# HGRN stage: the state products move behind a slot's first projection, and the gated output moves ahead of the state recurrence

## The diff under test

In slots with u > 0 `pe_h_U` no longer opens the slot. Where gate projections come first (u = 1, 2, and slot 38) it stands after the first of them; in the other slots it stands after hq. On VectorE `dve_h_mix` of unit n-2 now comes before `dve_h_S` of unit n-1. No instruction is added, removed or resized, and no buffer changes.

```diff
@@ pe_h
                 pe_g(e, n)
                 if n == 11:
                     pe_gt(e)
-                if u:
-                    pe_h_U(e, n - 1)
                 if u == 0:
...
                 elif u < 4:
-                    for m in t_work(n):
+                    work = t_work(n)
+                    for m in work:
                         pe_h_one(e, "hf", m)
+                        if m == work[0]:
+                            pe_h_U(e, n - 1)
                         pe_h_one(e, "hz", m)
                     if n == 38:
                         pe_m_wide(e, "mz", 0, 0, 1).then_inc(s["mz_p"])
+                        pe_h_U(e, n - 1)
                         pe_m_wide(e, "mz", 0, 1, 1).then_inc(s["mz_p"])
                     pe_h_hq(e, n)
+                    if not work and n != 38:
+                        pe_h_U(e, n - 1)
                     pe_h_hi(e, n)
                 else:
                     pe_h_hq(e, n)
+                    pe_h_U(e, n - 1)
                     pe_h_hi(e, n)
@@ dve_h
                 h, u, tok0, T, sample = h_unit(n)
+                if n >= 2:
+                    dve_h_mix(e, n - 2)
                 if u:
                     dve_h_S(e, n - 1)
-                if n >= 2:
-                    dve_h_mix(e, n - 2)
```

## The computation

```python
hq, hf, hi, hz, mu, mz, mo, mi, mf = jnp.split(proj, SPLIT_IDX, axis=-1)
f = lb + (1.0 - lb) * jax.nn.sigmoid(hf)
logf = jnp.log(f)
o_h, S_new = _hgrn2(hq, logf, hi, S_h, chunk)
y_h = _head_rms(o_h, hgrn_norm_g) * jax.nn.silu(hz)

def _hgrn2(q, logf, v, S0, chunk):
    k = -jnp.expm1(logf)
    def step(S, inp):
        G = jnp.cumsum(lfc, axis=1)
        ...
        A = jnp.einsum('bthk,btjhk,bjhk->bhtj', qc, decay, kc)
        o_intra = jnp.einsum('bhtj,bjhv->bthv', A, vc)
        o_inter = jnp.einsum('bthk,bhkv->bthv', qc * jnp.exp(G), S)
        kdec = kc * jnp.exp(GL[:, None] - G)
        S_new = jnp.exp(GL)[..., None] * S + jnp.einsum('bjhk,bjhv->bhkv', kdec, vc)
        return S_new, o_intra + o_inter
```

## Where the time went without the edit

| what | us |
|---|---|
| time before, median of 3 runs (lowest 982.74) | 984.39 |
| span of the profiled execution, slowest core (core 7) | 979.5 |
| spans of the 8 cores | 966.2 to 979.5 |
| TensorE busy, matmuls | 845.5 (86%) |
| VectorE busy | 607.9 (62%) |
| ScalarE busy | 519.2 (53%) |
| GpSimd busy | 252.8 (26%) |

### Its profile

The page is one execution under the profiler, slowest core; times in us unless marked ns, Lnnn a source line. Parts: engine busy times, 40 slices in busy tenths (PEclk is TensorE's granted clock), DMA queues, the critical chain, the costliest instruction groups (busy, mean ns, idle before and its releaser), DMA issues.

```text
span 979.5 us, 21204 instructions; the slowest of 8 cores (966.2 to 979.5 us)
## 1 busy us (share of the span) xinstructions
PE 845.5 (86%) x6698; PEld 479.7 (49%) x6698; DVE 607.9 (62%) x1294; ACT 519.2 (53%) x1008; POOL 252.8 (26%) x388
## 2 busy tenths in 40 slices
PE   1378998999999897988996899888997999799996
PEld 1244755555565655654553455544554455344442
DVE  3276677766667767744675666664775566666654
ACT  2276849496876968445554355544553455222221
POOL 2161020404132241324333223320333333301000
PEclk9999999989999999998999999999999999899999
DMA  9997132526454365423345132622352666849643
GB/s 168 222 227 146 25 82 79 113 75 132 91 135 91 97 127 131 119 79 113 89 108 141 48 98 87 152 78 67 97 120 87 122 132 150 194 135 127 211 146 112
DMA packets 80088, 116.40 MB, mean 119 GB/s; under 512 B 6458, under 2 KB 64350, under 8 KB 77936
## 3 DMA queue, kind: packets, MB, share of 16 engines
q1 hardware_dynamic: 69600, 88.29, 31.2%
q0 software_dynamic: 9232, 26.24, 17.2%
q10 hardware_dynamic: 1152, 0.52, 0.2%
HBM read 105.46 MB, written 35.81 MB: 144 GB/s over the span
## 4 chain that ended last, share of the span: by engine, by line
PE 58%; DVE 12%; issue 12%; ACT 7%; POOL 5%; DMA 4%; DVEq 0%; another core or an unknown queue 0%; SPq 0%; ACTq 0%; POOLq 0%
DMA arena<-xp 4%; PE bD L2225 3%; PE bA L2225 3%; PE bA L544 3%; PE bB L2225 3%; PE bC L544 3%; PE bC L2225 3%; PE bD L1501 3%; PE bB L1501 2%; PE bB L544 2%; PE bA L1501 2%; DVE mixT L919 2%; PE bD L544 2%; PE bC L1501 2%; DVE arena L995 2%
## 5 line engine op out<-in xcount | busy, mean ns | idle before, releaser
L1943 DVE SCALAR_TENSOR_TENSOR arena<-arena,gbc,bUT 128x512 f32<-128x512 f32 x64 | 47.5, 742 | 58.9 <-PE bUT L1615 58.8
L1931 DVE SCALAR_TENSOR_TENSOR arena<-arena,gbc,bUT 128x514 f32<-128x514 f32 x60 | 44.8, 747 | 62.6 <-PE bUT L1594 62.5
L1795 ACT ACTIVATE arena<-arena 128x256 bf16<-128x256 f32 x64 | 26.7, 418 | 75.4 <-DVE arena L1936 75.4
L490 POOL TENSOR_TENSOR arena<-arena 64x1024 bf16<-64x1024 bf16 x8 | 15.1, 1884 | 189.5 <-DVE arena L1023 189.5
L1487 POOL TENSOR_TENSOR arena<-arena 128x4 f32<-128x4 f32 (+1 forms) x20 | 18.8, 940 | 137.5 <-DVE arena L1997 134.8
L1457 POOL TENSOR_TENSOR mixT<-arena 128x512 bf16<-128x512 f32 (+1 forms) x40 | 38.6, 986 | 59.7 <-DVE arena L2146 59.6
L995 DVE SCALAR_TENSOR_TENSOR arena<-arena,bUT 128x128 f32<-128x128 f32 x120 | 41.6, 347 | 18.1 <-PE bUT L594 7.6
L808 ACT ACTIVATE arena<-arena 128x128 bf16<-128x128 f32 x128 | 44.7, 396 | 11.2 <-DVE arena L995 8.4
L544 PE MATMUL bC<-hT,wbuf 128*128 128x512 bf16 (+1 forms) x216 | 47.6, 359 | 3.3 <-DVE hT L218 1.6
L544 PE MATMUL bA<-hT,wbuf 128*128 128x512 bf16 (+1 forms) x200 | 44.5, 360 | 6.6 <-DVE hT L218 2.5
L1432 POOL CAST arena<-arena 128x512 bf16<-128x512 f32 x64 | 39.6, 619 | 41.1 <-DMA arena<-sC 41.0
(11 more groups left out here) (490 smaller groups left out, 2172.6 us busy)
## 6 DMA issues: line engine op xcount, KB each, us to landing
arena<-sC SPq DMA_DIRECT2D x64, 256.0 KB, 2.9
oCs<-arena SPq DMA_DIRECT2D x64, 256.0 KB, 3.2
mixT<-rsd SPq DMA_DIRECT2D x8, 1056.0 KB, 7.3
wbuf<-xp SPq DMA_DIRECT2D x16, 512.0 KB, 4.3
wbuf<-w_h POOLq DMA_DIRECT2D x12, 512.0 KB, 7.1
ohs<-arena SPq DMA_DIRECT2D x6, 1024.0 KB, 5.2
arena<-xp SPq DMA_DIRECT2D x10, 512.0 KB, 12.2
hT<-w_out POOLq DMA_DIRECT2D x8, 512.0 KB, 10.1
```

The lines of the kernel that those rows point to most:

```text
L1931: e.scalar_tensor_tensor(out=Cst, in0=Cst, scalar=gbc[:, 4 * (j - 1) + i, hm:hm + 1], in1=U, op0=ALU.mult, op1=ALU.add)._wait_ge(s["mU_p"] ...
L1943: e.scalar_tensor_tensor(out=Cin[r % 3], in0=Cin[r % 3], scalar=gbc[:, 16 + b, hm:hm + 1], in1=bUT.rearrange("p (a b) -> p a b", a=2)[:, : ...
```

## Timing with the edit

New time over old: 1.0366, so slower.

| | before | changed |
|---|---|---|
| median, us | 984.38 | 1023.93 (4 runs, lowest 1014.97) |
| ratio to before, 95% interval | | 1.0366 [1.0309, 1.0422] |
| spans of the 8 cores in the profiled execution, us | 966.2 to 979.5 | 998.9 to 1013.4 |
| mean granted TensorE clock of the cores | 0.964 to 0.974 | 0.942 to 0.955 |

The ratio and its interval leave disturbed executions out, so it is not the quotient of the medians. The change made the kernel 3.7% slower, outside the predicted 972 to 998 us.

What follows compares the result with a forecast made beforehand. TensorE was taken to set the HGRN stage's pace, so only idle time could move. About +0.3 us per head gave +2 us over seven heads, head 7 -1.5 us; called +2 us: 986 us, range 972 to 998.

Steps and rivals of the forecast that it cites:

- The wait for the copied keys goes, at most 12.5 us.: HGRN stage: TensorE's wait before the state products, about 0.4 us a slot, vanishes behind a projection; at most -12.5 us.
- a gain of 2% would need twice the idle time shown: Whole kernel: faster by over 2% would need twice the idle time in the profile rows; chance 0.03.
- The tanh starts about 1.2 us later, since the key product follows the recurrence.: Slot with u = 1: later state products delay recurrence, 1.67 us key product and ScalarE's tanh, to about 320.7 from 319.49.
- TensorE then idles about 1.1 us for the bank that the SiLU empties.: After the u = 1 slot's SiLU, ending about 324.5: TensorE wants its bank at about 323.4, so idles about 1.1 us.
- The gated output ahead of the recurrence costs perhaps 1 us in the slot with u = 3.: Late squares hold up the gated output, now ahead of the recurrence in the next two slots: perhaps 1 us at u = 3.
- Sum per head +0.3 us, and head 7 gains 1.5 us.: Per head -1.8 us for four waits, +1.2 to +3 us returned at u = 1 to 3; head 7, without gate projections, -1.5 us.

## Review

### Why the prediction was wrong

The prediction said 986 us, with a range of 972 to 998. The kernel took 1023.93 us, a ratio of 1.0366 [1.0309, 1.0422]. The extra time lies in the HGRN stage, which grew by 31.8 us.

**The main cause.** The change pushed a VectorE instruction behind a GpSimd one that blocks it, in four more heads, and this carries 14 to 18 of the stage's 31.8 us. In the slots with u = 1 (the second group of 512 prompt tokens of a head) the moved state products delay VectorE's second key product of the head (L919 before, L924 after; ScalarE's tanh waits for it). In heads 3 to 6 it began 2.8 to 3.1 us after the end of the scores of the slot before; after the change it began 3.8 to 4.1 us after them, 1.0 us later in one and the same head. In both kernels GpSimd starts to multiply a finished head by its norms (L482) 3.3 us after those scores, straight behind another of its multiplies (L498). Before, the key product of head 5 was issued at 317.72, while L498 was running, and went ahead of the norm multiply of 318.21: it took 1.67 us, and the norm multiply took 5.25 us.

```profile
314.64 3.60 POOL L498 TENSOR_TENSOR arena<-arena 128x2048 f32<-128x2048 f32 x1 [9.19 <-DVE arena L1045]
318.21 5.25 POOL L482 TENSOR_TENSOR mixT<-mixT 128x2112 bf16<-128x2112 bf16 x1
```

Its end, at 319.39, lies 1.15 us behind the end of L498. After, in head 4, it was issued at 292.27, behind a norm multiply of 291.46, and took 4.53 us while the multiply took 4.20. Its end lies 1.14 us behind the multiply's. So the price does not grow with the delay: in heads 2 to 6 of the kernel before and the changed one the key product ended 4.49 us after the scores when it was issued 2.8 to 3.1 us after them, and 8.67 us after them when it was issued 3.6 to 4.6 us after them. A delay of 1.0 us became one of 4.2 us. GpSimd had slack for a longer multiply, and the key product had none: ScalarE's tanh waits for it, the tanh's bank is the one that TensorE wants for the transposed keys, and TensorE stood 2.48 us. Four runs bear this out:
- with GpSimd's multiply made to wait for the key product, and nothing else taken out of the change, the stage gave back 16.6 of 31.8 us (ratio 1.0184), 3.0 us of it in the third head, which had the collision before the change as well;
- with the products put back to the front of the slots with u = 1 only, it gave back 18.1 us (ratio 1.0113);
- with the kernel before left as it was, except that in four heads the key product had to wait for the multiply and so ended as late without being blocked, the stage grew by 18.3 us (ratio 1.0200);
- with TensorE's order changed and VectorE's left alone, the whole loss was there (ratio 1.0349, stage 361.5 us).

The Trainium skill, SBUF — State Buffer, section "Who interferes with whom", states the rule: a VectorE instruction with two SBUF inputs contends with a GpSimd instruction that reads SBUF, and "Issue order, not op shape, decides who blocks." The trace agrees: the blocked key product ended 1.14 us behind the multiply that held it.

**The clock adds to it.** The gaps come first, the lower clock after them: TensorE idled 2.48 us, went to 1.2 GHz at 298.4 us, 0.6 us after that gap had ended, and its next projection took 3.57 us where 1.89 is usual. The stage spent 39.7 us more at 1.2 GHz than before. Half of that, about 20 us, is the most that it can have cost, if TensorE was busy throughout (an estimate; no run separates it from the idle time). The collision is not all of it: with GpSimd's multiply made to wait, the stage still spent 30.7 us at 1.2 GHz, against 17.9 before. The prediction priced waits at a full clock only. The Trainium skill, TensorE: Matmul & The Clock Gate, Part 1, says that the throttled state is the default and that activity lifts it; the order of events here agrees.

**Point by point.**
- *The wait for the copied keys goes, at most 12.5 us.* Right in kind: between 92 and 457 us it fell from 11.4 to 3.4 us. The time went up all the same. The side remark that a gain of 2% would need twice the idle time shown is loose: 2% is 19.7 us, 1.6 times the 12.5 us.
- *The tanh starts about 1.2 us later, since the key product follows the recurrence.* This step failed. Only the issue was shifted in the reckoning, and the duration of 1.67 us was taken over, although the norm multiply stood just behind. In the changed kernel the key product took 4.5 to 4.9 us in heads 3 to 6, and the tanh began 8.8 us after the scores of the slot before had ended, against 4.6 us in the kernel before: 4.2 us later. With the collision removed it began 5.1 to 5.5 us after them (in head 4 from 281.15 to 286.63), 0.5 to 0.9 us later than before.
- *TensorE then idles about 1.1 us for the bank that the SiLU empties.* Right where the collision is absent: 1.3 to 1.4 us with GpSimd's multiply made to wait, and 1.23 us when VectorE had its old order as well. A second wait like it, 1.22 us for the tanh's bank in the slot with u = 2, was missed.
- *The gated output ahead of the recurrence costs perhaps 1 us in the slot with u = 3.* Right in kind, too small: with VectorE's order alone changed that slot grew by 1.63 us and the one with u = 4, which was left out, by 1.14 us; the stage grew by 12.7 us, and the ratio was 1.0162 [1.0096, 1.0227].
- *Sum per head +0.3 us, and head 7 gains 1.5 us.* Mis-sized. Without the collision a head of the changed kernel grew by 3.0 us (41.1 to 44.1): the slot with u = 1 became 0.5 us shorter, and those with u = 2, 3 and 4 became 1.2, 1.6 and 0.7 us longer. Head 7 grew by 0.7 us. The two halves of the change do not add up: each without a new collision gives a ratio of 1.0162 and 1.0163 (stage 341.3 and 345.1 us), both together 1.0184 (343.8 us).

The sign for the collision stood in the trace before. There the third head (h = 2) already had it:

```profile
188.13 4.21 POOL L482 TENSOR_TENSOR mixT<-mixT 128x2112 bf16<-128x2112 bf16 x1
188.41 5.08 DVE L919 SCALAR_TENSOR_TENSOR mixT<-arena 128x1088 bf16<-128x1088 f32 x1
...
193.58 0.69 ACT L756 ACTIVATE arena<-bD,arena 128x512 f32<-128x512 f32 x1 [8.74 <-DVE mixT L919]
...
194.52 0.38 PE L622 MATMUL bD<-identb,mixT 128*128 128x128 bf16 x4 [1.61 <-ACT arena L756]
...
197.58 3.57 PE L544 MATMUL bA<-hT,wbuf 128*128 128x512 bf16 x8 [0.83 <-ACT mixT L762]
```

Its key product was issued 0.28 us behind the norm multiply and took 5.08 us, and the clock fell at 196.4 us, after the gap of 1.61 us. The longest tanh wait of 8.7 us, beside the usual 4.57, was this head. This head took 47.3 us, and each of the next three 41.5.

**What stays open.** How the rest, 14 to 18 us of the stage, divides between late banks, late scaled states and the lower clock is shown by waits only, not by runs that remove one at a time.

### What to carry to other kernels

Before moving work behind a projection to hide a short wait, follow what hangs on it (here recurrence, key product, tanh, bank) to the next place where the busiest engine waits for it, and ask what the later instructions will meet on other engines. Look at the longest instance of each instruction, not at the mean: one at four times its usual duration, with GpSimd busy beside it, shows what a small delay will make of the others. Where a VectorE instruction with two SBUF inputs and a GpSimd one fall close together, let a semaphore fix that the one without slack goes first.

### What the runs showed of the hardware

- The same key product (128x1088, both inputs in SBUF) took 1.28 us alone and 3.8 to 5.1 us when issued 0.3 to 1.6 us after GpSimd's norm multiply had begun, less the later it came: it ended 1.15 us behind that multiply each time. It took 1.3 to 1.9 us when it was issued while the GpSimd multiply ahead of the norm multiply was running, and ended 1.15 us behind that one. To be issued 0.28 us behind the norm multiply was enough for 5.08 us in the kernel before. The multiply took 4.20 us alone and 5.25 us when the key product was issued first.
- TensorE's clock fell to 1.2 GHz in every head that had the collision, just behind one gap of 2.48 us (1.61 us in the third head); of the two shorter gaps that follow it (0.67 us each in the slot shown), the second came when the clock was low already. It fell without a new collision too: with only VectorE's order changed it fell once in each of heads 3 to 5 on five of the eight cores, on the slowest one behind gaps of 0.93, 0.86 and 0.74 us in head 4. In heads 3 to 5 of the kernel before, where no gap was longer than 0.8 us, it stayed at 2.4 GHz.
